# Two accumulation banks and a nine-slot ring in the expert stage of a hybrid decoder step

## The chip, the cores and the metric

The kernel runs on one core of one Trainium2 chip. The metric is device microseconds (us) for one execution. A profiled execution also gives a span, from the first to the last instruction, and times inside the span are counted from its start. Engines are named as the profile names them: PE is TensorE, PEld its weight loads, DVE is VectorE, ACT is ScalarE, POOL is GpSimd, SP is SyncE. Sixteen DMA engines move all data between HBM and SBUF.

## The reference

One decoder layer runs over 1024 prompt tokens and 32 sample tokens: a convolution, an RWKV recurrence, stick-breaking attention, an output projection, and then an expert layer ("peer"), in which each token picks 16 experts in each of 8 heads out of 16384:

```python
q = (xb @ w_query).reshape(T, PEER_HEADS, 2, PEER_DK // 2)
s = einsum('thcd,hcnd->thcn', q, sub_keys)
s1, i1 = top_k(s[:, :, 0], 16);  s2, i2 = top_k(s[:, :, 1], 16)
top_s, pos = top_k((s1[..., :, None] + s2[..., None, :]).reshape(T, 8, 256), 16)
e = take_along_axis(cand_i, pos);  gate = softmax(top_s)
act = gelu(einsum('thkd,td->thk', u_tab[e], xb))
y = einsum('thk,thkd->td', gate * act, v_tab[e])
```

The result is x + y, and one final RMSNorm follows. All arithmetic is float32.

## The kernel before

Projection, convolution, recurrence and the first attention block come first, and take about 1000 us. The rest is the function `peer`. It cuts the tokens into nine blocks (`NBLK`): eight of 128 prompt tokens and a last one that holds the 32 sample tokens. Each block has eight turns (`PH`, one per head), so there are 72 turns (`TURNS`).

**A turn of the expert layer.** The u row and the v row of an expert are stored joined, as one row of 2 x 1024 floats, 8 KB. A *pick* is one expert for each of the 128 tokens of a block, fetched by one indirect DMA of POOL (L1270): 128 rows, one to a partition, into one slot of the ring `uv` of `RING` slots. A turn of a prompt block has 16 picks. In the last block the 16 choices of the 32 tokens are spread over the 128 partitions, so a turn has four picks. In all there are 8 x 128 + 32 = 1056 picks. They are numbered m = 0, 1, 2, ... and use slot m % RING.

Picks are worked on in pairs (`GP` = 2), in this order:

1. POOL waits for the turn's expert numbers (written by DVE, L1320), then for `uv_free` to reach m - RING + 1, and issues the fetch.
2. DVE waits for the landing and takes the dot product of the u half with the token's row (L1537), one pick after the other.
3. ACT computes the gelu of the pair's two numbers (L1688), DVE multiplies by the gate (`weigh`, L1342), and ACT makes one diagonal matrix per pick, `diag` (L1696), and counts `diag_done`.
4. PE waits for both diagonals (L1891), and multiplies them with the v halves, adding into PSUM (L1901 for prompt blocks, L1895 for the last block). Its last matmul adds 2 to `uv_free`.

A prompt pair is eight matmuls of 64x64 weights and 512 columns. PE's array is cut into four tiles: row half r takes tokens r*64 to r*64+63, and column half c takes pick c of the pair. Bank `Y[r][j]` gets column half j of the output, with pick 0 in partitions 0 to 63 and pick 1 in partitions 64 to 127. So four banks are used, and each output is there in two parts. In the trace one float32 matmul shows as two records, so a prompt pair is 16 records. A pair of the last block is four matmuls (eight records), one after the other on one tile.

**The block's sum.** When a block's 128 picks are added, DVE adds the banks to the residual rows `x1` (`add_values`, L1345 to L1358): eight additions of 64x512 in two rounds, the second waiting for the first. This stands in DVE's order after the first pair of the next block. PE waits for it before it starts the next block's sums (L1886). ACT's final norm of the block waits for it too (L1569).

**Beside the turns.** DVE chooses the experts of turn t + 2 in four pieces while it works on turn t (`choose`; in the last block two pieces stand after each of the two pairs). PE computes the scores of turn t + 3 after a pair of turn t. The attention of later blocks, the attention of the sample tokens and the output projection of the next block are laid out by hand, one *beat* per pair, on PE, DVE, ACT and POOL. Each engine takes its instructions in this written order. POOL also fetches cache pages (L1250), and SP's queue loads weights, tiles and residuals.

**Memory.** The ring takes 8 KB per slot of each partition. Bass reserves a scratch for the descriptors that POOL writes, 16384 bytes of each partition as the kernel before builds it.

Of the kernel before, what the change touches and what calls it, by code (L numbers as in the profile page):

```python
# [11 lines left out]
ALU = mybir.AluOpType  # L12
# [4 lines left out]
D = 1024  # L17
# [3 lines left out]
NS = DB * DS  # L21
# [24 lines left out]
PH = 8  # L46
# [922 lines left out]

def peer(nc, io, sb):  # L970

    RING = 8
    GP = 2
    PAGES = 8
    HN = 2 * KEYS
# [7 lines left out]
    last = lambda b: b == NBLK - 1  # L983
# [4 lines left out]
    groups_of = lambda t: picks_of(t // PH) // GP  # L988
    after = lambda t: at_pick(t, picks_of(t // PH))
    rows = [slice(r * HT, (r + 1) * HT) for r in range(2)]  # L990
    SUMS = lambda b: 2 if last(b) else 8

    Z, LOGIT, SOFT, LATER, DIFF, OUT, KEEP = 0, 9, 10, 10, 12, 12, 21
    K_PAGES, V_PAGES = -4, 5
# [52 lines left out]
    with ExitStack() as ctx:  # L1047
# [3 lines left out]
        uv = t_("uv_rows", [P, RING, 2 * D])  # L1051
        h2, h2t, x1 = t_("p_h2", [P, 2, D]), t_("p_h2t", [P, DC, P]), t_("p_x1", [P, 2, D])
# [11 lines left out]
        diag = t_("diag", [P, 2 * GP, P])  # L1064
# [11 lines left out]
        zb, sa, sw = logit[:, 0, 0:NK * HQ], logit[:, 1, 0:NK * HQ], soft[:, 0, 0:NK * HQ]  # L1076
        suf = after_[:, :, :].rearrange("p h q -> p (h q)")[:, 0:NPG * HQ]
        ps = lambda name: ctx.enter_context(nc.psum_tensor(name, [P, 512], F32))
        Y = [[ps(f"peer_y{r}{n}") for n in range(2)] for r in range(2)]
        S, B = ps("peer_s"), [ps(f"beside{n}") for n in range(3)]  # L1080
        WK = [Y[0][0], Y[0][1], Y[1][0], Y[1][1]]
        const_in, close_in, key_in, wq_in = sem("p_const"), sem("p_close_in"), sem("p_key_in"), [sem(f"p_wq_in{n}") for n in range(2)]
        wk_done, wk_kept, eps_set = sem("wk_done"), sem("wk_kept"), sem("p_eps_set")
        uv_in = [sem(f"uv_in{n}") for n in range(RING)]
        dotted, uv_free = sem("dotted"), sem("uv_free")
        gelu_done, weights_done, diag_done = sem("gelu_done"), sem("weights_done"), sem("diag_done")
        score_done, score_kept, exps_done = sem("score_done"), sem("score_kept"), sem("exps_done")
        summed, y_ready, y_out = sem("p_summed"), sem("y_ready"), sem("y_out")
# [188 lines left out]
        def _(dve):  # L1277
# [67 lines left out]
            def add_values(b):  # L1345

                s = b % 2
                dve.wait_ge(uv_free, after(PH * b + PH - 1))
                dve.wait_ge(KV.sem, KV.at("x1", b))
                for c in range(1 if last(b) else 2):  # L1350
                    if c:
                        dve.wait_ge(summed, 8 * b + 4)
                    for r in range(1 if last(b) else 2):
                        at = slice(0, NS) if last(b) else rows[r]
                        of = slice(0, NS) if last(b) else rows[c]
                        for k in range(2):
                            half = slice(k * 512, (k + 1) * 512)
                            nc.vector.tensor_tensor(x1[at, s, half], x1[at, s, half], Y[r][k][of, :], ALU.add).then_inc(summed, 1)  # L1358

            def normalise(b):  # L1360

# [164 lines left out]
            for t in range(TURNS):  # L1526
                b, h = divmod(t, PH)
                if h == 0:
                    dve.wait_ge(KV.sem, KV.at("h2", b))
                for q in range(groups_of(t)):  # L1530
                    g = at_group(t, q)
                    for k in range(GP):
                        m = g * GP + k
# [22 lines left out]
        def _(act):  # L1556
# [9 lines left out]

            def norm(b):
                s, n = b % 2, rows_of(b)
                act.wait_ge(summed, 8 * b + SUMS(b))  # L1569
                F.did(nc.scalar.activation(h2[0:n, b % 2, :], x1[0:n, s, :], ACT.Square, accum_out=ssq[0:n, 0:1]), "ssq")  # L1570
                act.wait_ge(F.sem, F.at("ssq", b))
                F.did(nc.scalar.activation(rstd[0:n, :], ssq[0:n, 0:1], ACT.Sqrt, bias=sb.eps[0:n, 0:1], scale=1.0 / D), "root")
# [134 lines left out]
        def _(pe):  # L1707
# [175 lines left out]
            for t in range(TURNS):  # L1883
                b, h = divmod(t, PH)
                if h == 0 and b:
                    pe.wait_ge(summed, 8 * b)  # L1886
                for q in range(groups_of(t)):
                    for k in range(0, GP, 2):
                        m = at_group(t, q) * GP + k
                        begin, end = h == 0 and q == 0 and k == 0, h == PH - 1 and m + 2 == after(t)  # L1890
                        pe.wait_ge(diag_done, m + 2)  # L1891
                        if last(b):
                            for c in range(2):
                                for j in range(2):
                                    ins = nc.tensor.matmul(Y[0][j][0:NS, :], diag[:, (m + c) % (2 * GP), 0:NS],  # L1895
                                                           uv[:, (m + c) % RING, D + j * 512:D + (j + 1) * 512],
                                                           start=begin and c == 0, stop=end and c == 1)
                        else:
                            for j in range(2):
                                for c, r in ((0, 0), (0, 1), (1, 0), (1, 1)):  # L1900
                                    ins = nc.tensor.matmul(Y[r][j][rows[c], :], diag[rows[r], (m + c) % (2 * GP), rows[r]],  # L1901
                                                           uv[rows[r], (m + c) % RING, D + j * 512:D + (j + 1) * 512],
                                                           start=begin, stop=end)
                        ins.then_inc(uv_free, 2)
                    if q == (1 if groups_of(t) > 1 else 0) and t + LEAD + 1 < TURNS:
                        score(t + LEAD + 1)
                    if not last(b):
                        beside(b, h * groups_of(t) + q)
# [158 lines left out]
```

## Time and profile before

| | |
|---|---|
| median of 3 runs | 4056.25 us (4051.25 to 4056.88) |
| the profiled execution | 4055.63 us |
| its span | 4053.4 us, mean granted PE clock 0.846 |
| busy share of the span | PE 71%, DVE 66%, ACT 37%, POOL 34%, PEld 33% |
| DMA | 1248 MB, of which 1132.54 MB on POOL's queue |

Busy shares are means over stages that differ; what holds a stage is read from that stage. The first fetch of a pick is issued at 1007 us and the last at 4027 us. Times further down that are not marked otherwise are of the profiled execution.

### The profile page before, as it was taken

The numbers are of one execution on the slowest core, as the hardware profiler recorded it, in microseconds if no ns is written. First come the engines' busy times: TensorE is split into PE (matmuls) and PEld (weight loads), VectorE is DVE, ScalarE is ACT, GpSimd is POOL, SyncE is SP. The second block draws the span as 40 slices with busy tenths as digits, with TensorE's granted clock in tenths as the row PEclk, the third lists the DMA queues.
The fourth block names the chain that finished last, engine by engine and source line by source line (L and its number), as shares of the span: only waits on it lengthen the run. The fifth ranks groups of instructions, "written<-read, shape, count | busy, mean of one in ns | idle before, by whom it ended". The sixth has DMA issues, their size and how long they took to land.

```text
span 4053.4 us, 53311 instructions
## 1 busy us (share of the span) xinstructions
PE 2863.6 (71%) x18798; PEld 1350.9 (33%) x18798; DVE 2671.7 (66%) x6677; ACT 1485.9 (37%) x3026; POOL 1364.3 (34%) x1230
## 2 busy tenths in 40 slices
PE   6999777736676676667667676776768776667656
PEld 3545567614222232223223232332323332222211
DVE  1376233342867777877877787678768776777775
ACT  1121222113426334532743483267338422232222
POOL 0000000000443544454455345445434535454421
PEclk9999998868888788878888887888788888788877
DMA  2101100015999999999999999999999999999964
GB/s 81 39 26 59 58 1 0 2 46 183 404 417 399 411 417 411 405 407 415 410 391 416 411 385 413 417 400 402 414 412 401 390 417 413 402 417 416 410 239 162
DMA packets 225745, 1248.22 MB, mean 308 GB/s; under 512 B 33200, under 2 KB 62032, under 8 KB 90224
## 3 DMA queue, kind: packets, MB, share of 16 engines
q0 software_dynamic: 160256, 1132.54, 68.6%
q1 hardware_dynamic: 65264, 112.87, 7.8%
q8 instruction: 118, 1.93, 0.2%
q14 instruction: 107, 0.88, 0.1%
HBM read 1232.20 MB, written 13.11 MB: 307 GB/s over the span
## 4 chain that ended last, share of the span: by engine, by line
DMA 30%; DVE 16%; PE 14%; ACT 7%; issue 5%; POOL 4%; SPq 0%; DVEq 0%; ACTq 0%; POOLq 0%
DMA uv_rows<-in_peer_uv,expert 24%; PE peer_y L1901 9%; DVE uv_rows L1537 5%; DMA pages_ring<-out_k_new 5%; POOL uv_rows L1270 4%; PE peer_s L1715 2%; ACT L1688 2%; ACT diag L1696 2%; DMA w_out_rows<-in_w_out 1%; ACT L1634 1%; PE beside L1736 1%; DVE p_x L1358 1%; PE peer_y L1895 1%; DVE same L1316 1%; DVE same L1314 1%
## 5 line engine op out<-in xcount | busy, mean ns | idle before, releaser
L1901 PE MATMUL peer_y<-uv_rows,diag 64*64 64x512 f32 x8192 | 1275.8, 753 | 814.4 <-ACT diag L1696 778.0
L1270 POOL DMA_INDIRECT uv_rows<-in_peer_uv,expert x1056 | 1210.5, 1146 | 1735.7 <-PE peer_y L1901 1280.0
L1537 DVE CUSTOM_DVE_ANT_0 uv_rows<-uv_rows,p_h 128x1024 f32<-128x1024 f32 x1056 | 1275.4, 1223 | 504.8 <-DMA uv_rows<-in_peer_uv,expert 500.6
L1901 PEld LDWEIGHTS peer_y<-uv_rows,diag 64*64 64x64 f32 x8192 | 317.4, 160 | 1500.5 <-ACT diag L1696 979.4
L1696 ACT ACTIVATE diag<-p_ident,weights 128x128 f32<-128x128 f32 x1024 | 355.0, 394 | 499.7 <-DVE weights L1342 499.5
L1688 ACT ACTIVATE gelu<-hidden 128x2 f32<-128x2 f32 x528 | 107.4, 203 | 1134.0 <-DVE hidden L1537 1129.5
L523 PE MATMUL proj<-mix,w_in_tile 128*128 128x512 f32 x672 | 297.9, 602 | 18.3 <-DVE mix L332 18.3
L1715 PE MATMUL peer_s<-wk,p_h2t 128*128 128x256 f32 x1152 | 281.9, 400 | 2.3 <-ACT p_h2t L1587 1.3
L1715 PEld LDWEIGHTS peer_s<-wk,p_h2t 128*128 128x128 f32 x1152 | 223.4, 199 | 108.5 <-issue 77.1
L1688 ACT ACT_TABLE_LOAD x196 | 251.5, 1283 | 3.5
L633 POOL COPY v_c<-prc 128x192 f32 (+1 forms) x17 | 5.8, 343 | 638.1 <-POOLq L86 349.2
L523 PEld LDWEIGHTS proj<-mix,w_in_tile 128*128 128x128 f32 x672 | 127.8, 193 | 172.1 <-issue 153.2
L1342 DVE TENSOR_TENSOR weights<-gelu,p_gate 128x2 f32<-128x2 f32 x528 | 85.1, 161 | 132.6 <-ACT gelu L1688 123.8
L1895 PE MATMUL peer_y<-uv_rows,diag 128*32 128x512 f32 x128 | 84.2, 824 | 64.3 <-ACT diag L1696 56.2
L1811 PE MATMUL beside<-q_padded,pages_ring 128*128 128x256 f32 x216 | 70.6, 448 | 82.2 <-DMA pages_ring<-out_k_new 81.3
L1736 PE MATMUL beside<-w_out_rows,mix_block 128*128 128x512 f32 x180 | 89.9, 624 | 25.2 <-DMA w_out_rows<-in_w_out 24.9
L348 DVE TENSOR_TENSOR prc<-prc 128x1088 f32<-128x1088 f32 x11 | 14.2, 1289 | 121.8 <-ACT prc L217 121.8
L1565 ACT ACT_TABLE_LOAD x71 | 91.1, 1283 | 1.3
L212 ACT ACTIVATE prc<-proj 128x512 f32<-128x512 f32 x15 | 9.0, 597 | 223.3 <-PE proj_tails L523 223.3
L1537 DVE DVE_READ_ACCUMULATOR2_ANT hidden<- 128x1 f32 x1056 | 86.2, 82 | 0.0
L1811 PEld LDWEIGHTS beside<-q_padded,pages_ring 128*128 128x128 f32 x216 | 39.8, 208 | 133.8 <-issue 111.7
L1823 PE MATMUL beside<-soft,s_tri 128*128 128x512 f32 (+1 forms) x112 | 75.2, 760 | 8.1 <-DVE soft L1470 8.0
(317 smaller groups left out, 3989.4 us busy)
## 6 DMA issues: line engine op xcount, KB each, us to landing
w_out_rows<-in_w_out SPq DMA_DIRECT2D x72, 512.0 KB, 8.2
uv_rows<-in_peer_uv,expert POOLq DMA_INDIRECT x1056, 11.4
w_in_tile<-in_w_in SPq DMA_DIRECT2D x24, 512.0 KB, 3.8
uv_rows<-in_w_query SPq DMA_DIRECT2D x4, 2048.0 KB, 10.8
pages_ring<-out_k_new SPq DMA_DIRECT2D x36, 192.0 KB, 27.6
pages_ring<-out_v_new SPq DMA_DIRECT2D x36, 192.0 KB, 25.9
p_x<-in_x_rows SPq DMA_DIRECT2D x9, 512.0 KB, 7.9
mix<-in_xT SPq DMA_DIRECT2D x8, 528.0 KB, 6.9
```

Of the source, the lines that this page charges most:

```text
L523: last = nc.tensor.matmul(out, w[:, i % 3, c, :], h[:, c, lo:lo + size], start=c == 0, stop=c == DC - 1)
L1270: pool.indirect_dma_start(out=uv[:, m % RING, :], out_offset=None, in_=io["peer_uv"], in_offset=bass.IndirectOffsetOnAxis(ap=expert[:, t % ...
L1342: nc.vector.tensor_tensor(wgt[:, g % 2, :], gel[:, g % 2, :], gate[:, t % 4, q * GP:(q + 1) * GP], ALU.mult)\
L1537: nc.vector.tensor_tensor_reduce(out=uv[:, m % RING, 0:D], in0=uv[:, m % RING, 0:D], in1=h2[:, b % 2, :], scale=1.0, scalar=0.0, op0=ALU.m ...
L1565: nc.scalar.activation(expo[:, :], top[:, :], ACT.Exp, bias=neg[:, 0:1], accum_out=esum[:, 0:1]).then_inc(exps_done, 1)
L1688: nc.scalar.activation(gel[:, g % 2, :], hid[:, g % 2, :], ACT.Gelu_apprx_tanh).then_inc(gelu_done, 1)
L1696: nc.scalar.activation(diag[:, m % (2 * GP), 0:n], eye[:, 0:n], ACT.Copy, scale=wgt[:, g % 2, k:k + 1])\
L1715: ins = nc.tensor.matmul(S[:, 0:HN], h2t[:, c, :], wk[:, c, h * HN:(h + 1) * HN], start=c == 0, stop=c == DC - 1)
L1736: ins = nc.tensor.matmul(B[n][:, :], left[:, :], wo[:, c % 2, n * 512:(n + 1) * 512], start=c == 0, stop=c == DC - 1)
L1811: ins = nc.tensor.matmul(B[0][:, i * P:(i + 2) * P], page[:, kt % 4, h // 2 * P:(h // 2 + 1) * P], qpad[:, h:h + 2, :], start=True, stop=True)
L1895: ins = nc.tensor.matmul(Y[0][j][0:NS, :], diag[:, (m + c) % (2 * GP), 0:NS], uv[:, (m + c) % RING, D + j * 512:D + (j + 1) * 512], start= ...
L1901: ins = nc.tensor.matmul(Y[r][j][rows[c], :], diag[rows[r], (m + c) % (2 * GP), rows[r]], uv[rows[r], (m + c) % RING, D + j * 512:D + (j + ...
```

## The change

The change does four things.

- The ring `uv` has nine slots in place of eight. The descriptor scratch is built with 8192 bytes per partition, so the 8 KB of the ninth slot come from it. Everything else in SBUF keeps its size.
- The prompt sums use two banks, `Y[0]` and `Y[1]`. Row half r still takes the tokens of that half, but column half j of the array now takes column half j of the output. So the four tiles work on one pick, and bank `Y[r]` has output columns 0 to 511 in partitions 0 to 63 and columns 512 to 1023 in partitions 64 to 127. The matmuls are as many, of the same shape. The two banks that come free are used in the preparation of `wk` only.
- PE waits for one diagonal at a time, does one pick (four matmuls, or two in the last block), and adds 1 to `uv_free` after each pick.
- `add_values` makes four additions of 64x512 for a prompt block in place of eight, with no wait in between. The counts of `summed` follow.

```diff
-    RING = 8
+    RING = 9
...
-    SUMS = lambda b: 2 if last(b) else 8
+    SUMS = lambda b: 2 if last(b) else 4
...
-        Y = [[ps(f"peer_y{r}{n}") for n in range(2)] for r in range(2)]
+        Y = [ps(f"peer_y{r}") for r in range(2)]
         S, B = ps("peer_s"), [ps(f"beside{n}") for n in range(3)]
-        WK = [Y[0][0], Y[0][1], Y[1][0], Y[1][1]]
+        WK = [Y[0], Y[1], ps("wk_a"), ps("wk_b")]
...
-                for c in range(1 if last(b) else 2):
-                    if c:
-                        dve.wait_ge(summed, 8 * b + 4)
-                    for r in range(1 if last(b) else 2):
-                        at = slice(0, NS) if last(b) else rows[r]
-                        of = slice(0, NS) if last(b) else rows[c]
-                        for k in range(2):
-                            half = slice(k * 512, (k + 1) * 512)
-                            nc.vector.tensor_tensor(x1[at, s, half], x1[at, s, half], Y[r][k][of, :], ALU.add).then_inc(summed, 1)
+                for k in range(2):
+                    half = slice(k * 512, (k + 1) * 512)
+                    if last(b):
+                        nc.vector.tensor_tensor(x1[0:NS, s, half], x1[0:NS, s, half], Y[k][0:NS, :], ALU.add).then_inc(summed, 1)
+                    else:
+                        for r in range(2):
+                            nc.vector.tensor_tensor(x1[rows[r], s, half], x1[rows[r], s, half], Y[r][rows[k], :], ALU.add).then_inc(summed, 1)
...
-                    pe.wait_ge(summed, 8 * b)
+                    pe.wait_ge(summed, 4 * b)
                 for q in range(groups_of(t)):
-                    for k in range(0, GP, 2):
+                    for k in range(GP):
                         m = at_group(t, q) * GP + k
-                        begin, end = h == 0 and q == 0 and k == 0, h == PH - 1 and m + 2 == after(t)
-                        pe.wait_ge(diag_done, m + 2)
+                        begin, end = h == 0 and q == 0 and k == 0, h == PH - 1 and m + 1 == after(t)
+                        pe.wait_ge(diag_done, m + 1)
                         if last(b):
-                            for c in range(2):
-                                for j in range(2):
-                                    ins = nc.tensor.matmul(Y[0][j][0:NS, :], diag[:, (m + c) % (2 * GP), 0:NS],
-                                                           uv[:, (m + c) % RING, D + j * 512:D + (j + 1) * 512],
-                                                           start=begin and c == 0, stop=end and c == 1)
+                            for j in range(2):
+                                ins = nc.tensor.matmul(Y[j][0:NS, :], diag[:, m % (2 * GP), 0:NS],
+                                                       uv[:, m % RING, D + j * 512:D + (j + 1) * 512], start=begin, stop=end)
                         else:
-                            for j in range(2):
-                                for c, r in ((0, 0), (0, 1), (1, 0), (1, 1)):
-                                    ins = nc.tensor.matmul(Y[r][j][rows[c], :], diag[rows[r], (m + c) % (2 * GP), rows[r]],
-                                                           uv[rows[r], (m + c) % RING, D + j * 512:D + (j + 1) * 512],
-                                                           start=begin, stop=end)
-                        ins.then_inc(uv_free, 2)
+                            for r, j in ((0, 0), (1, 0), (0, 1), (1, 1)):
+                                ins = nc.tensor.matmul(Y[r][rows[j], :], diag[rows[r], m % (2 * GP), rows[r]],
+                                                       uv[rows[r], m % RING, D + j * 512:D + (j + 1) * 512], start=begin, stop=end)
+                        ins.then_inc(uv_free, 1)
...
-    nc = bacc.Bacc("TRN2", target_bir_lowering=False, num_devices=1)
+    nc = bacc.Bacc("TRN2", target_bir_lowering=False, num_devices=1, dynamic_dma_scratch_size=8192)
```

## Rows read from the trace of the kernel before

**Rows 1.** The page's 40 slices of the span: DMA busy tenths and GB/s.
```profile
DMA  2101100015999999999999999999999999999964
GB/s 81 39 26 59 58 1 0 2 46 183 404 417 399 411 417 411 405 407 415 410 391 416 411 385 413 417 400 402 414 412 401 390 417 413 402 417 416 410 239 162
```

**Rows 2.** Windows: the stage, a clean stretch, five of the 10 us stretches.
```profile
core 0: us, PE busy (x) PEld busy (x) DVE busy (x) ACT busy (x) POOL busy (x), PEclk, DMA share, GB/s
1030.00:3880.00 2850.00, 1968.98 (x11234) 800.64 (x11232) 2145.48 (x5542) 1233.66 (x2487) 1307.48 (x1148) 0.83 1.00 408
1500.00:1560.00 60.00, 48.06 (x231) 18.81 (x224) 38.91 (x100) 16.57 (x42) 23.41 (x22) 0.89 1.01 418
1060.00:1070.00 10.00, 9.51 (x56) 3.11 (x60) 9.79 (x25) 5.97 (x13) 4.19 (x3) 0.75 0.75 285
2040.00:2050.00 10.00, 9.44 (x67) 4.44 (x60) 7.84 (x21) 6.03 (x13) 6.53 (x5) 0.94 0.83 320
3180.00:3190.00 10.00, 9.09 (x68) 4.46 (x60) 8.51 (x26) 5.19 (x10) 5.58 (x5) 0.93 0.76 279
3870.00:3880.00 10.00, 3.69 (x16) 0.79 (x16) 9.30 (x35) 4.33 (x9) 4.48 (x4) 0.71 0.90 340
```

**Rows 3.** Waits, 1030 to 3880 us: total us, times, longest.
```profile
POOL uv_rows L1270 <- PE peer_y L1901: 1272.6, 380, 9.7
DVE uv_rows L1537 <- DMA uv_rows<-in_peer_uv,expert: 492.8, 437, 2.7
PE peer_y L1901 <- DVE p_x L1358: 35.0, 7, 5.6
```

**Rows 4.** DMA, whole span: POOL's queue, and its fetches, us to landing.
```profile
q0 software_dynamic: 160256, 1132.54, 68.6%
uv_rows<-in_peer_uv,expert POOLq DMA_INDIRECT x1056, 11.4
```

**Rows 5.** Timeline, 3068 to 3086 us, POOL's fetches and PE's pairs.
```profile
3073.22 1.06 POOL L1270 DMA_INDIRECT uv_rows<-in_peer_uv,expert  x1 [0.30 <-issue]
...
3077.26 3.69 PE L1901 MATMUL peer_y<-uv_rows,diag 64*64 64x512 f32 x16 [4.12 <-ACT diag L1696]
...
3081.80 1.60 POOL L1270 DMA_INDIRECT uv_rows<-in_peer_uv,expert  x1 [7.52 <-PE peer_y L1901]
...
3083.50 1.95 PE L1901 MATMUL peer_y<-uv_rows,diag 64*64 64x512 f32 x16
```

**Rows 6.** Lines by form, 1030 to 3880 us: busy, mean ns, idle before.
```profile
L1270 POOL DMA_INDIRECT uv_rows<-in_peer_uv,expert x1020 | 1169.6, 1147 | 1501.4 <-PE peer_y L1901 1272.6 <-issue 191.8 <-DVE cand L1300 22.7
L1696 ACT ACTIVATE diag<-p_ident,weights 128x128 f32<-128x128 f32 x1018 | 352.9, 394 | 497.5 <-DVE weights L1342 497.3 <-PE peer_y L1901 0.2
```

**Rows 7.** Chain that ended last, 3880 to 3890 us: start, us, what.
```profile
3881.59 1.28 DVE p_x L1358 x2
...
3884.25 0.57 issue
...
3885.54 1.30 DVE p_x L1358 x2
```

**Rows 8.** Timeline, 3918 to 3948 us, a turn of the last block.
```profile
3922.77 0.53 ACT L1696 ACTIVATE diag<-ident_groups,weights 128x32 f32<-128x32 f32 x2 [4.40 <-DVE weights L1342]
...
3923.36 6.33 PE L1895 MATMUL peer_y<-uv_rows,diag 128*32 128x512 f32 x8 [6.09 <-ACT diag L1696]
```

**Rows 9.** Timeline, 4018 to 4054 us, the last turn's fetches and dot products.
```profile
4025.61 0.94 POOL L1270 DMA_INDIRECT uv_rows<-in_peer_uv,expert  x1 [2.97 <-PE peer_y L1895]
...
4026.85 1.26 POOL L1270 DMA_INDIRECT uv_rows<-in_peer_uv,expert  x1 [0.30 <-issue]
...
4029.35 1.22 DVE L1537 CUSTOM_DVE_ANT_0 uv_rows<-uv_rows,p_h 128x1024 f32<-128x1024 f32 x1 [2.05 <-DMA uv_rows<-in_peer_uv,expert]
...
4034.18 1.22 DVE L1537 CUSTOM_DVE_ANT_0 uv_rows<-uv_rows,p_h 128x1024 f32<-128x1024 f32 x1 [3.17 <-DMA uv_rows<-in_peer_uv,expert]
...
4036.55 1.22 DVE L1537 CUSTOM_DVE_ANT_0 uv_rows<-uv_rows,p_h 128x1024 f32<-128x1024 f32 x1 [1.14 <-DMA uv_rows<-in_peer_uv,expert]
```

More of the change, by code:

```diff
@@ L1568, in norm @@
                 s, n = b % 2, rows_of(b)
-                act.wait_ge(summed, 8 * b + SUMS(b))
+                act.wait_ge(summed, 4 * b + SUMS(b))
                 F.did(nc.scalar.activation(h2[0:n, b % 2, :], x1[0:n, s, :], ACT.Square, accum_out=ssq[0:n, 0:1]), "ssq")
```

## The prediction, made before the changed kernel was run

> **What bounds the kernel now.** I read the slices of the page first [rows 1]. From slice 11 on, about 1030 us, until about 3880 us the DMA engines are busy nine tenths and more in every slice and move some 410 GB/s; ahead of that and behind it they are not. The reader is to see a plateau: this stage runs as fast as the rows of the expert table arrive. POOL's queue alone holds 68.6% of all the engines' time in the whole span [rows 4].
>
> Then I cut the stage into windows [rows 2]. As a whole it has a DMA share of 1.00 at 408 GB/s (407.7 as the mean of 285 stretches of 10 us). A clean stretch, 1500 to 1560 us, has 1.01 at 418. DVE is busy for 2145 of 2850 us there (0.75) and PE for 1969 (0.69): both have room. In 20 of the 285 stretches the DMA share is below 0.97, the first at 1060 us and the last at 3870 us; the first, the last and two others stand in the rows. These 20 have a mean of 330 GB/s, the other 265 one of 413.5. So the stage is DMA at its rate, with some twenty holes in it.
>
> The waits say who makes the holes [rows 3]. POOL waited for PE's sums 380 times, 1273 us in total and 9.7 us at the longest: the ring is nearly always full, and a fetch goes out when a slot comes free. DVE waited 493 us for landings: the consumer is normally ahead of the DMA. A fetch takes 11.4 us from issue to landing [rows 4], and one fetch is 128 x 8 KB = 1.049 MB, at 418 GB/s 2.51 us. So 11.4 / 2.51, some four and a half fetches, are in flight, and the other slots are landed and being worked on.
>
> One hole in full [rows 5]: POOL's last fetch is issued at 3073.2 us. PE's next pair waits 4.1 us for a diagonal, starts at 3077.3 and takes 3.69 us. Only at 3081.8 does POOL get a slot, 7.5 us after it was ready. By then what was queued has run out. A pair that comes without such a delay takes 1.95 us (the row at 3083.5).
>
> **What the holes cost.** 20 stretches of 10 us at 330.2 in place of 413.5 GB/s lose 200 x (1 - 330.2/413.5) = 40.3 us, 2.0 us each. The largest is the one at 3180 us: 10 x (1 - 279/413.5) = 3.25 us.
>
> **The ninth slot** keeps one more fetch queued when the consumer is late: 2.51 us of DMA work per hole. It needs no instruction. POOL's own fetch instruction is 1.15 us [rows 6] against 2.51 us per fetch of DMA, so POOL can fill it.
>
> **One pick at a time on PE.** The four matmuls of a pick end after half of the pair's time: the first slot comes free 0.98 us (of 1.95) to 1.85 us (of 3.69) sooner [rows 5]. PE also need not wait for the second diagonal, 0.39 us [rows 6]. Together about 1.3 us for the first slot and 0.4 us for the second. The cost is one more wait and one more count per pair on PE. The trace of before has no pair split in this way. From below the split costs nothing: the eight matmuls and their weight loads remain, and the four tiles follow each other in the same order (row half 0, 1, 0, 1 on column half 0, 0, 1, 1). From above, a split pair could take what the slowest full pair shown takes, 3.69 us. I take nothing, as the row at 1.95 is the one with the same work and no delay, and keep the upper end for a rival. PE waiting for the first diagonal of a pair has nothing new queued behind it; that wait is there now.
>
> So ring and early release cover 2.51 + 1.3 = 3.8 us per hole, more than the largest (3.25). What is not covered: the hole also gave the consumer time to catch up. DVE's work per fetch is 0.75 x 2.51 = 1.9 us, so it regains 0.6 us per fetch, and a lag of 2.5 us takes four fetches, 10 us, to heal. Of the 20 stretches some follow each other (3170 and 3180; 2030 and 2040). I take 85% of 40.3: **34 us**. Bounds: nothing, if the lag only moves on to the next hole, and 40.3, if all close.
>
> **The block's sum.** Eight additions and the wait in the middle lie on the path at the last block: from 3881.59 to 3886.84 is 5.25 us, of which 0.57 is the wait [rows 7]. Four additions of 0.65 are 2.6. DVE is not waiting for DMA there, so **2.6 us** are gained. At the seven other boundaries PE waits for the sum, 35 us [rows 3], 5 us each; there the same 2.6 us shorten holes that are counted above, and I add nothing.
>
> **The last block.** It is not held by DMA: the GB/s fall to 239 and 162 [rows 1]. Each turn runs in a circle: weights, diagonals, PE's sums, the next scores, their choice on DVE, weights again. PE's pair starts behind the second diagonal [rows 8], two of which take 0.53 us; now it starts after the first, 0.27 us sooner. Six turns close the circle: **1.6 us**.
>
> **The end.** The last two fetches wait for the ring: the one at 4025.61 waited 2.97 us for PE, and DVE waits for each landing, with dot products at 4029.35, 4034.18 and 4036.55 us [rows 9]. With nine slots the third fetch reuses a slot of a pair already summed, and the fourth the first of the pair being summed, about 2.6 us sooner. Landings then follow at 2.51 us: 4031.9 and 4034.4. The last dot product is **2.1 us** earlier, and all that follows.
>
> **The scratch.** Nothing in the trace of before shows POOL waiting for descriptor room. From below it costs nothing. From above it would hold POOL at eight fetches in flight or fewer; I take nothing and keep that as a rival.
>
> **Sum.** 34 + 2.6 + 1.6 + 2.1 = 40.3. The profiled execution took 4055.63 us, so 4015.3; the median of the runs is 0.6 us above it: **4016 us**.
>
> **A rule beside the rows.** The clean stretch moves 418 GB/s at a DMA share of 1.01 [rows 2]. The Trainium skill's HBM Reference (Access) says that a core that streams alone measures about 425 GB/s and is bounded by its 16 DMA engines; the trace agrees within 2%. By that figure the stage's 2850 x 407.7 = 1162 MB would take an estimated 2734 us, 116 us less than now.
>
> **The rivals.** *A, the lag moves on* (0.20): the ring hides one hole and the next is deeper. For it: two pairs of holes lie within 20 us of each other, and ACT and PE are as late as before. Against: DVE and PE have a quarter and more of their time free. A quarter to half of 40.3 comes back: 10 to 20, and 6.3 from the ends, 4029 to 4040 us.
>
> *B, the rate itself rises* (0.05): with more queued, all of the stage runs at the clean 418: 1162 MB in 2780 us, 70 us less, with 6.3 from the ends 3980. Against: in the 265 full stretches the engines' share is already 1.
>
> *C, the scratch holds no more than eight fetches* (0.06): the ninth slot does not help. Then early release alone covers at most 1.3 us of each hole: over the 20, 25 us, with 6.3 from the ends 4025; if it holds fewer than now, each slot lost deepens 20 holes by 2.51, 50 us: about 4100. 
>
> *D, slower* (0.06): the split pair drains the array between its two picks. At 3.69 us for each of 510 pairs PE gets 510 x 1.74 = 887 us more work, 2856 us in all, and with half of the 35 us that it waits for the block's sum the stage is 2874 us, 24 us longer than now: some 4074. It decides from about 1.3 us more per pair, where PE's share of the shortened stage passes 0.94. For it: no row has this order of banks and waits. Against: same tiles, same loads.
>
> *No change* (0.06): the holes stay, since some other wait makes them, and only the ends gain: 4049 us.
>
> **How the numbers follow.** The forecast has 0.57, its own range 4005 to 4029. 0.2% of the time, 8 us, is about what a measurement of this kernel can tell from no change. Faster: 0.57 + 0.20 + 0.05 and half of C, 0.85. Same: no change and a little of C, 0.07. Slower: D and the rest of C, 0.08. The range for 8 in 10 reaches over A and C's first half, and not to B or D: 4004 to 4045.
>
> **What would show it.** The DMA share at or above 0.98 in nearly all 10 us stretches, the stage's end some 34 us earlier; fetches landing after 13 to 14 us; half as many additions of the block's sum, at the same 0.68 us; PE's pairs at 1.95 us as two halves; the last two fetches without a wait for PE of 3 us. It is wrong if the holes remain with POOL still waiting for PE (A), if POOL's fetch instruction gets longer or landings stay at 11.4 us (C), or if PE's busy time in the stage grows (D).

## The result and the profile after

The changed kernel takes 4034.06 us (median of 9 runs, 4027.08 to 4042.88) where the kernel before takes 4052.04 (9 runs, 4039.76 to 4057.63): a ratio of 0.9958 [0.9945, 0.9972]. It is faster, by 0.42%. The forecast was 4016 us, a gain of 1.0%. The sign held. The time lies in the range for 8 in 10 (4004 to 4045), but outside the forecast's own (4005 to 4029) and in that of rival A. The size was less than half of what was forecast. (The nine runs of the kernel before have a median 4 us under that of the three from which the forecast started.) The profiled execution took 4034.06 us, its span is 4032.2 us and the mean granted PE clock 0.846, as before.

The slices of the page after, DMA tenths and GB/s, answer to [rows 1]:

```profile
DMA  2101100005999999999999999999999999999964
GB/s 81 40 26 59 59 1 0 1 30 184 408 419 412 417 412 411 408 412 415 406 403 414 410 384 416 419 409 405 417 412 405 377 418 414 418 415 416 410 250 168
```

The plateau is the same plateau. Some low slices rose (399 to 412, 391 to 403, 400 to 409), others did not (385 and 390 are now 384 and 377). Windows of the kernel after, with the columns of [rows 2]: the stage, the clean stretch, and four of the 10 us stretches that have a low DMA share.

```profile
1030.00:3860.00 2830.00, 1968.76 (x11224) 801.13 (x11222) 2125.84 (x5489) 1232.37 (x2483) 1313.01 (x1144) 0.83 1.01 410
1500.00:1560.00 60.00, 47.24 (x232) 18.52 (x231) 39.65 (x107) 16.91 (x44) 20.60 (x21) 0.91 1.01 418
...
2390.00:2400.00 10.00, 7.33 (x42) 3.15 (x42) 9.40 (x22) 9.64 (x18) 3.87 (x4) 0.83 0.89 343
2410.00:2420.00 10.00, 10.00 (x76) 4.27 (x74) 8.52 (x24) 5.20 (x10) 4.79 (x5) 1.00 0.86 315
3170.00:3180.00 10.00, 10.00 (x68) 4.66 (x60) 8.35 (x24) 4.50 (x11) 2.20 (x2) 0.89 0.72 292
3180.00:3190.00 10.00, 6.06 (x44) 1.75 (x36) 7.27 (x22) 5.64 (x11) 7.87 (x8) 0.83 0.82 296
```

Of 283 such stretches 9 are below 0.97, where 20 of 285 were. The holes at 1060 and 1280 us are gone. The one around 3180 us is as deep as ever. The full stretches are no faster: they have a mean of 412.7 GB/s, where those of before had 413.5.

Waits after, 1030 to 3860 us (total us, times, longest), beside [rows 3]:

```profile
POOL uv_rows L1270 <- PE peer_y L1896: 1285.2, 492, 9.4
DVE uv_rows L1535 <- DMA uv_rows<-in_peer_uv,expert: 500.9, 437, 3.0
PE peer_y L1896 <- DVE p_x L1356: 18.8, 7, 3.5
POOL pages_ring L1250 <- PE beside L1838: 6.7, 1, 6.7
```

POOL waits for PE more often and as long in total: slots come back one at a time. The last line is one wait of 6.7 us for the place of a cache page, not for a slot of the ring. The kernel before has that wait too, at 2.7 us (L1840 there is L1838 after), in a row that was not shown yet:

```profile
POOL pages_ring L1250 <- PE beside L1840: 2.7, 1, 2.7
```

POOL's queue and its fetches, beside [rows 4], and two groups of lines by form (busy, mean ns, idle before), beside [rows 6], the first with its row of the kernel before:

```profile
q0 software_dynamic: 160256, 1132.54, 68.8%
...
uv_rows<-in_peer_uv,expert POOLq DMA_INDIRECT x1056, 15.2
```

```profile
L1901 PE MATMUL peer_y<-uv_rows,diag 64*64 64x512 f32 x8160 | 1270.1, 753 | 797.2 <-ACT diag L1696 760.7 <-DVE p_x L1358 35.0
...
L1896 PE MATMUL peer_y<-uv_rows,diag 64*64 64x512 f32 x8144 | 1272.0, 755 | 775.9 <-ACT diag L1694 756.0 <-DVE p_x L1356 18.8
...
L1270 POOL DMA_INDIRECT uv_rows<-in_peer_uv,expert x1016 | 1172.5, 1154 | 1466.7 <-PE peer_y L1896 1285.2 <-issue 181.5
```

A fetch now lands after 15.2 us instead of 11.4, so more of them are queued. POOL's instruction stays at 1.15 us.

Timeline after, the sum of the last prompt block, the last turn's fetches, its last dot product and PE's last pair, beside [rows 7] and [rows 9], and ahead of them its first fetch:

```profile
1008.13 1.14 POOL L1270 DMA_INDIRECT uv_rows<-in_peer_uv,expert  x1 [105.78 <-DVE best L1293]
...
3869.05 2.83 DVE L1356 TENSOR_TENSOR p_x<-p_x,peer_y 64x512 f32<-64x512 f32 x4
```

```profile
4003.97 1.92 POOL L1270 DMA_INDIRECT uv_rows<-in_peer_uv,expert  x1 [18.32 <-DVE expert L1320]
...
4007.43 0.94 POOL L1270 DMA_INDIRECT uv_rows<-in_peer_uv,expert  x1 [0.30 <-PE peer_y L1892]
...
4008.68 0.94 POOL L1270 DMA_INDIRECT uv_rows<-in_peer_uv,expert  x1 [0.30 <-issue]
...
4018.55 1.23 DVE L1535 CUSTOM_DVE_ANT_0 uv_rows<-uv_rows,p_h 128x1024 f32<-128x1024 f32 x1 [1.14 <-DMA uv_rows<-in_peer_uv,expert]
...
4020.63 3.62 PE L1892 MATMUL peer_y<-uv_rows,diag 128*32 128x512 f32 x8 [0.71 <-ACT diag L1694]
```

Three rows of the kernel before are needed beside these and were not shown yet: its first fetch, the first fetch of its last turn, and PE's last pair.

```profile
1006.80 1.14 POOL L1270 DMA_INDIRECT uv_rows<-in_peer_uv,expert  x1 [105.68 <-DVE best L1293]
...
4019.47 1.92 POOL L1270 DMA_INDIRECT uv_rows<-in_peer_uv,expert  x1 [15.44 <-DVE expert L1320]
...
4038.84 6.61 PE L1895 MATMUL peer_y<-uv_rows,diag 128*32 128x512 f32 x8 [3.21 <-ACT diag L1696]
```

With these the whole difference of the two spans can be laid out.

| piece of the span | before | after | change | forecast |
|---|---|---|---|---|
| up to the first fetch | 1006.8 | 1008.1 | +1.3 | 0 |
| first fetch to the first addition of the last prompt block | 2874.8 | 2860.9 | -13.9 | -34 |
| the additions | 5.25 | 2.83 | -2.4 | -2.6 |
| from there to the first fetch of the last turn | 132.6 | 132.1 | -0.5 | -1.6 |
| that fetch to the last dot product | 17.1 | 14.6 | -2.5 | -2.1 |
| last dot product to the end | 16.9 | 13.7 | -3.2 | 0 |
| sum | 4053.4 | 4032.2 | -21.2 | -40.3 |

Behind the stage the forecast was 6.3 us and 8.6 came. Nearly all that is missing is in the stage itself: 13.9 us in place of 34.

### The profile page after: what moved, and what is told of

Same layout as the page of the kernel before. It is cut to its first block, busy times and chain, and to the rows that moved or that the text cites. A ratio compares the mean times of both kernels' runs of the same rounds, so it can differ in the third digit from the quotient of the medians.

```text
span 4032.2 us, 53279 instructions
## 1 busy us (share of the span) xinstructions
PE 2864.8 (71%) x18798; PEld 1353.8 (34%) x18798; DVE 2656.1 (66%) x6645; ACT 1486.0 (37%) x3026; POOL 1373.2 (34%) x1230
## 3 DMA queue, kind: packets, MB, share of 16 engines
q0 software_dynamic: 160256, 1132.54, 68.8%
## 4 chain that ended last, share of the span: by engine, by line
DMA 35%; DVE 15%; PE 13%; ACT 7%; issue 4%; POOL 2%; SPq 0%; DVEq 0%; POOLq 0%; ACTq 0%
DMA uv_rows<-in_peer_uv,expert 30%; PE peer_y L1896 7%; DVE uv_rows L1535 5%; DMA pages_ring<-out_k_new 5%; PE peer_s L1713 2%; POOL uv_rows L1270 2%; ACT L1686 1%; ACT diag L1694 1%; ACT L1632 1%; PE peer_y L1892 1%; DVE same L1316 1%; DVE same L1314 1%; DVE pick L1318 1%; PE beside L1734 1%; DVE weights L1342 1%
## 5 line engine op out<-in xcount | busy, mean ns | idle before, releaser
L1250 POOL DMA_INDIRECT pages_ring<-in_cache_k,page_rows x64 | 73.0, 1141 | 25.9 <-issue 19.2
## 6 DMA issues: line engine op xcount, KB each, us to landing
uv_rows<-in_peer_uv,expert POOLq DMA_INDIRECT x1056, 15.2
uv_rows<-in_w_query SPq DMA_DIRECT2D x4, 2048.0 KB, 10.2
```

## The experiments

**What was to be told apart.** My theory after the result: the ninth slot and the early release of a slot fill the same holes, so the second of them finds little left; and less was to be had than I had counted. Rivals: the halved scratch costs something that eats the gain; the split pair on PE does; another wait on POOL took the place of the old one; the consumers (ACT and DVE) are so busy late in each block that no ring helps there.

Idle time below is worked out from windows of 10 us: over the stretches with a DMA share under 0.97, 10 us x (1 - share / mean share of the others), summed. "Low stretches" gives their number and this sum. The stage is the time from the landing of the first turn's last pick to that of the last prompt pick; the windows end ahead of that landing. For the kernels before and after the sum of the sections above stands, with one stretch more, worth 1.1 and 0.8 us. The sets ran on several chips, each beside the kernel before, so kernels are compared by their ratios.

| kernel | median us (runs) | ratio to before | landing us | low stretches, idle us | stage us |
|---|---|---|---|---|---|
| before | 4052 to 4058 | 1 | 11.4 | 20, 26 | 2817.7 |
| scratch_only | 4055.07 (12) | 1.0005 [0.9991, 1.0019] | 11.5 | 19, 22 | 2821.7 |
| ring_only | 4039.27 (8) | 0.9955 [0.9940, 0.9971] | 13.8 | 13, 16 | 2806.6 |
| banks_only | 4036.20 (6) | 0.9951 [0.9933, 0.9969] | 11.9 | 6, 7 | 2803.9 |
| after | 4034.06 (9) | 0.9958 [0.9945, 0.9972] | 15.2 | 9, 11 | 2803.6 |
| four_adds_by_pairs | 4050.74 (12) | 0.9987 [0.9977, 0.9998] | 11.4 | 15, 20 | 2811.7 |
| pages_later | 4027.51 (6) | 0.9932 [0.9908, 0.9957] | 15.2 | 6, 4 | 2804.2 |
| pages_later_again | 4034.68 (5) | 0.9944 [0.9931, 0.9958] | 15.4 | 6, 6 | 2801.2 |
| eight_slots_pages_later | 4034.02 (6) | 0.9940 [0.9924, 0.9957] | 12.6 | 8, 6 | 2806.2 |
| ln_as_exp | 4022.41 (5) | 0.9920 [0.9905, 0.9936] | 15.8 | 5, 9 | 2800.6 |
| ln_as_exp_pages_later | 4030.75 (5) | 0.9936 [0.9922, 0.9949] | 15.8 | 6, 5 | 2800.5 |
| ring7 | 4060.23 (10) | 1.0006 [0.9995, 1.0018] | 10.2 | 19, 16 | 2830.7 |
| ring6 | 4226.69 (4) | 1.0424 [1.0407, 1.0441] | 8.9 | 76, 84 | 2989.3 |

**scratch_only**: the kernel before with only the scratch halved.

```diff
-    nc = bacc.Bacc("TRN2", target_bir_lowering=False, num_devices=1)
+    nc = bacc.Bacc("TRN2", target_bir_lowering=False, num_devices=1, dynamic_dma_scratch_size=8192)
```

> The kernel before with the descriptor scratch halved and nothing else. Theory 1 and the forecast: the same within 0.2%, fetch instruction of POOL at 1.15 us. Theory 2: slower by some 8 us, since the full stretches of the changed kernel move 0.3% less per us than those of before.

Nothing changed, within 0.2%, and fetches landed after 11.5 us. Halving the scratch costs nothing that shows with eight slots; with nine no kernel has the full scratch to set beside it. Rival C of the prediction, that the scratch holds no more than eight fetches, falls with the next run, in which the ninth slot works on the halved scratch.
**ring_only**: the kernel before with the nine slots and the halved scratch alone; sums, pairs and additions as before.

```diff
-    RING = 8
+    RING = 9
-    nc = bacc.Bacc("TRN2", target_bir_lowering=False, num_devices=1)
+    nc = bacc.Bacc("TRN2", target_bir_lowering=False, num_devices=1, dynamic_dma_scratch_size=8192)
```

> The kernel before with nine slots and the scratch of 8192 bytes; sums by pairs on four banks as before. The forecast's account of the holes (each lag is up to 3.3 us, one slot hides 2.5) gives some 32 us of the stage and 1 at the end, about 4020. Theory 1 (in the stretches with late attention the consumer is slower than the DMA for 50 us and more, so a slot only delays the hole): 9 to 13 us, all in the stage, 4040 to 4045, and the hole at the start of block 6 is deeper than before. Theory 2 (the halved scratch slows the transfers): no gain or a loss.

0.45% faster, close to theory 1. The slot works alone: landings go to 13.8 us, and six low stretches go (the one behind the landing not counted). At block boundaries they stay; PE still waits 35.7 us in all for the eight additions there. Windows of ring_only, three low stretches, the last just behind the last prompt landing:

```profile
3170.00:3180.00 10.00, 8.53 (x44) 4.24 (x48) 8.52 (x24) 5.64 (x11) 4.44 (x4) 0.83 0.85 297
3180.00:3190.00 10.00, 6.17 (x56) 2.00 (x52) 8.82 (x26) 6.12 (x13) 6.68 (x7) 0.93 0.70 248
3860.00:3870.00 10.00, 3.52 (x16) 0.80 (x16) 9.32 (x33) 4.15 (x9) 4.76 (x4) 0.83 0.75 288
```

**banks_only**: the changed kernel without the ninth slot.

```diff
-    RING = 9
+    RING = 8
-    nc = bacc.Bacc("TRN2", target_bir_lowering=False, num_devices=1, dynamic_dma_scratch_size=8192)
+    nc = bacc.Bacc("TRN2", target_bir_lowering=False, num_devices=1)
```

> The changed kernel with eight slots and the scratch of before: two banks, one pick at a time, four additions. The forecast's account (early release covers 1.3 us of each hole) gives some 21 us of the stage and 4 to 5 at the ends, about 4030. Theory 1: the stage gains 3 to 6 us, mostly at the block boundaries, and the part behind the last prompt landing some 6, so 4043 to 4047. Fetches land after some 12 us.

0.49% faster, with 7 us of idle left. The stage gained 13.8 us, where the forecast's account gave some 21 and theory 1 no more than 3 to 6, so both missed. Each half alone gives what both together give (0.45, 0.49 and 0.42%, one within the interval of the others). The two are substitutes: my sum had added them. The ninth slot on top lengthens the time to landing, from 11.9 to 15.2 us, and nothing else that shows.

**four_adds_by_pairs**: banks_only, but PE waits for both diagonals and frees both slots at the end of the pair. What is left of the change is the sum in four additions.

```diff
-                        pe.wait_ge(diag_done, m + 1)
+                        pe.wait_ge(diag_done, m - m % GP + GP)
...
-                        ins.then_inc(uv_free, 1)
+                        if k == GP - 1:
+                            ins.then_inc(uv_free, GP)
```

> Eight slots and the scratch of before, two banks and four additions, but PE waits for both diagonals and frees both slots at the end of the pair. If early release does the work in the middle of the blocks, the holes at the block boundaries go (1 us of idle engines each) and those some 275 us into a block stay: idle engines 18 to 21 us of the stage (28.9 before, 13.4 with early release), and the part behind the last prompt landing 179 to 181 us: 4043 to 4047. If the four additions do all of it, the same as two banks with early release, some 4036.

0.13% faster, at the edge of what these runs can tell from no change. The 20 us of idle are those expected if the early release does the work in the middle of the blocks; the time is 4 us above the 4043 to 4047 that went with them. PE's wait for the sum falls to 17.8 us, about as in the changed kernel, but the holes in the middle of a block stay. Windows of four_adds_by_pairs, then of banks_only, at the same three places:

```profile
1060.00:1070.00 10.00, 10.00 (x61) 2.97 (x54) 9.45 (x25) 5.95 (x11) 4.85 (x4) 0.80 0.73 276
1280.00:1290.00 10.00, 8.49 (x44) 2.60 (x44) 8.08 (x24) 9.38 (x18) 3.33 (x3) 0.71 0.73 279
2040.00:2050.00 10.00, 10.00 (x63) 4.77 (x56) 8.03 (x21) 5.47 (x11) 6.04 (x6) 0.82 0.81 296
```

```profile
1060.00:1070.00 10.00, 4.98 (x18) 1.55 (x19) 8.96 (x22) 8.16 (x15) 3.33 (x3) 0.66 1.01 397
1280.00:1290.00 10.00, 6.66 (x28) 2.05 (x32) 9.40 (x25) 9.65 (x17) 1.96 (x2) 0.66 1.01 407
2040.00:2050.00 10.00, 10.00 (x66) 5.21 (x59) 7.99 (x21) 5.44 (x11) 6.22 (x6) 0.87 0.96 353
```

The early release closes what the additions do not: shares of 0.73, 0.73 and 0.81 become 1.01, 1.01 and 0.96. It is the larger part of banks_only.

**pages_later**: the changed kernel, with the key pages of the sample attention fetched two beats later (K_PAGES, which sets POOL's place for L1250).

```diff
-    K_PAGES, V_PAGES = -4, 5
+    K_PAGES, V_PAGES = -2, 5
```

> The changed kernel with the key pages of each sample sequence fetched two beats later in POOL's order. Theory 3 (with nine slots POOL runs further ahead of PE, reaches the key page whose slot the attention of block 7 still uses, and all row fetches stand behind it): the hole of 4.5 us at the start of block 6 goes, 3 to 5 us faster than the changed kernel, and the wait of a page fetch for PE (6.7 us) is gone. If that wait only stands where PE's lag would make POOL wait anyway, the time is the same as the changed kernel's.

It tests the wait for a page. Timeline of the changed kernel, POOL, at the hole of 3180 us:

```profile
3171.09 1.05 POOL L1270 DMA_INDIRECT uv_rows<-in_peer_uv,expert  x1 [1.38 <-PE peer_y L1896]
3178.86 1.26 POOL L1250 DMA_INDIRECT pages_ring<-in_cache_k,page_rows  x1 [6.71 <-PE beside L1838]
3180.42 1.31 POOL L1270 DMA_INDIRECT uv_rows<-in_peer_uv,expert  x1 [0.30 <-issue]
3182.03 0.95 POOL L1270 DMA_INDIRECT uv_rows<-in_peer_uv,expert  x1 [0.30 <-issue]
```

POOL works in its written order. It comes to a page fetch whose place in `pages_ring` PE's attention still reads; it waits 6.7 us, and every row fetch waits behind it, though slots are free (the next two go out with no wait for PE). The sooner slots come free, the earlier POOL gets there and the longer it stands: 2.7 us in the kernel before, 4.4 in ring_only, 5.4 in banks_only, 6.7 in the changed kernel. Before, the fetches at the hole of 3180 us waited for slots (5.2 and 5.5 us), and the page wait came behind it, at 3191 us. With the pages two beats later the same stretches of pages_later are full:

```profile
3170.00:3180.00 10.00, 8.06 (x56) 4.40 (x56) 8.46 (x26) 5.02 (x10) 6.95 (x8) 1.00 1.00 385
3180.00:3190.00 10.00, 4.84 (x40) 1.38 (x44) 9.34 (x25) 6.74 (x14) 7.87 (x8) 0.88 1.01 415
```

The hole's cause is shown; a weaker one stays ahead of it (0.92 at 3160 us). Its worth in time is not: the two sets of runs gave 0.9932 and 0.9944, their intervals meet that of the changed kernel, and the stage is 0.6 us longer in one profile and 2.4 us shorter in the other. The six runs of the first set lie in two groups some 16 us apart (4018 to 4020 and 4035 to 4039), so their median says little.

**pages_later_again**: the same kernel as pages_later.

> The kernel whose key pages are fetched two beats later, once more, since its six runs lay in two groups 18 us apart. If the gain over the changed kernel is real (one hole of 4.5 us and what follows it): ratio to before 0.993 to 0.995, below the changed kernel's 0.9958. If the first six were a lucky draw: 0.9955 to 0.9965.

0.9944: in both sets it beats the kernel before; that it beats the changed kernel is not shown, since the intervals meet.

**eight_slots_pages_later**: banks_only with the key pages two beats later.

```diff
-    K_PAGES, V_PAGES = -4, 5
+    K_PAGES, V_PAGES = -2, 5
```

> Two banks, early release, eight slots, key pages two beats later. If the ninth slot is worth something once no page fetch stands in its way, this has more idle engines than the 8.8 us of nine slots with the pages later, some 11 to 13, and is 2 to 4 us slower than that; if the slot is redundant beside early release, the same time and the same idle share, some 9 us.

0.9940, and 6 us of idle: with the page wait gone too, eight slots do what nine do.

**ring7 and ring6**: the changed kernel with seven and with six slots (default scratch).

```diff
-    RING = 9
+    RING = 7
```

> The changed kernel with seven slots and the scratch of before. The forecast's account (a slot is 2.5 us at each of some 20 holes) has each slot worth 30 to 50 us, so slower than eight slots by that much, about 4075. If lags beyond what eight slots with early release cover are rare, a slot is worth little and the price grows only as slots go: 15 to 30 us slower than eight slots, 4050 to 4065, idle engines 30 to 45 us.

> The same with six slots. Some 15 us of consumer work per fetch leave no more than a fetch or two in flight at times: idle engines over 100 us, 4130 to 4250. This gives the curve of the price of a slot: large from six to seven, less from seven to eight, and what eight to nine showed.

The price of a slot, all with the early release and the four additions: from six to seven 166 us, from seven to eight 24, from eight to nine nothing that shows. Seven slots with both take the time of eight without them (1.0006): together they are worth one slot. Both times lie in the ranges expected for a slot of little worth, but not the idle time: 16 us at seven slots (30 to 45 expected) and 84 at six (over 100). Most of what these kernels lose is not idle engines: their other stretches move 409.5 and 399.3 GB/s at a DMA share of 1.01 and 1.00, and with seven slots the stage is 13 us longer than before at 9 us less of idle, counted alike. Windows of the clean stretch, ring7 and then ring6:

```profile
1500.00:1560.00 60.00, 44.65 (x231) 16.96 (x230) 39.66 (x105) 15.89 (x43) 23.41 (x22) 0.91 1.01 412
```

```profile
1500.00:1560.00 60.00, 46.58 (x262) 21.16 (x264) 37.29 (x98) 12.64 (x38) 22.95 (x20) 0.87 0.97 382
```

Before, with eight slots, and after, with nine, this stretch has 418 GB/s [rows 2]; with seven it has 412, with six 382.

**ln_as_exp and ln_as_exp_pages_later**: the changed kernel, and pages_later, with the Ln of the attention's soft step replaced by Exp. The attention's weights are then not those of the reference; ACT loses a table load of 1.28 us ahead of each of these steps.

```diff
-                AA.did(nc.scalar.activation(x, x, ACT.Ln, bias=1.0), "ln")
+                AA.did(nc.scalar.activation(x, x, ACT.Exp, bias=1.0), "ln")
```

> The changed kernel, with the Ln of the attention's soft step replaced by Exp, so that ScalarE needs no change of its function table for it; the attention's weights are then not those of the reference. Theory 'overload': the holes that nine slots leave stand where the attention makes ScalarE and VectorE too busy to catch up (ScalarE 0.85 busy from 1980 to 2050 us and 0.87 from 2300 to 2410, with a GB/s of 393 and 395 there). Of the 15 table loads of 1.28 us outside the gelu line in that first stretch some 5 to 10 go, 6 to 13 us of ScalarE's 59, and those holes close: GB/s there above 405, the stage some 5 us shorter, ratio to before about 0.9945. Rival 'no slot is free for another reason': the holes stay, GB/s there below 398, ratio 0.996 as for the changed kernel.

> The same replacement of Ln by Exp (the attention's weights are not those of the reference), on the kernel whose key pages are fetched two beats later. Theory 'overload': both known causes of the holes left are gone, so nearly every 10 us stretch has a DMA share of 0.98 and more, the stage is 8 to 10 us shorter than in the changed kernel, ratio about 0.991 to 0.993. The clean rate of 413 GB/s in the full stretches stays: the stage cannot get under some 2793 us. Rival: holes closed here only open others, ratio 0.9955.

Windows, 2300 to 2410 us: the changed kernel, ln_as_exp, ln_as_exp_pages_later.

```profile
2300.00:2410.00 110.00, 86.83 (x471) 36.04 (x472) 91.00 (x226) 95.84 (x143) 41.93 (x38) 0.85 1.00 395
```

```profile
2300.00:2410.00 110.00, 85.79 (x508) 36.77 (x507) 93.82 (x233) 81.90 (x131) 44.84 (x40) 0.89 0.99 394
```

```profile
2300.00:2410.00 110.00, 84.07 (x484) 35.45 (x486) 92.56 (x232) 84.16 (x136) 45.14 (x38) 0.91 1.00 401
```

ACT loses 12 to 14 us of work there and the rate stays at 394 or goes to 401: "overload" missed its 405. The stage is some 3 us shorter in both (2800.5), no more than two runs of pages_later differ by. That the profiled execution of ln_as_exp gained more as a whole comes from ahead of the stage: its first fetch is at 997.9 us, 10 us earlier than in the changed kernel, and 7 of these 10 are there at 895 us already, before any line that was edited; I don't take it as an effect of the edit. So overload is at best a small part, and what holds the stretches that stay low at 2030, 2390 and 2410 us remains open; in the last two POOL waits for PE, 5.0 us until 2397 and 4.3 us until 2415. The view of the DMA packets says what such a stretch has instead. The changed kernel, 2300 to 2410 us, then 1500 to 1560 us:

```profile
DMA packets 8227, 43.43 MB, mean 395 GB/s; under 512 B 810, under 2 KB 2916, under 8 KB 3300
```

```profile
DMA packets 3871, 25.07 MB, mean 418 GB/s; under 512 B 429, under 2 KB 429, under 8 KB 1197
```

67 packets under 2 KB for each MB against 17, and fewer GB/s at nearly the same DMA share (1.00 and 1.01). For most of that stretch the engines are not waiting for a fetch. That the small packets cause the lower rate is a guess from these lines, not shown: the kernel before has 86 of them for each MB in the same 110 us and moves 397 GB/s, no less.

## Why the prediction missed its size

**The step that failed is "What the holes cost", with the 85% taken of it.** The mechanism held: more depth and earlier slots close holes, and the stage gets shorter. The term was 34 us and measured 13.9.

- *The base was counted in the wrong unit.* I multiplied 200 us by the missing GB/s, 1 - 330/413.5, and got 40.3. But a slot can only fill time in which the engines are idle. The same 20 stretches have a mean DMA share of 0.879 where the others have 1.013, so 200 x (1 - 0.879/1.013) is 26 us; 85% of that is 22. The shares stand in the same windows, beside the GB/s: at 2040 us 0.83 and 320 [rows 2], a fifth of the bytes missing and rather less of the time. POOL's queue shows the same from the other end: 68.6% of 4053.4 us [rows 4] and 68.8% of 4032.2 us are 2781 and 2774 us, so the engines' time for the same bytes hardly changed (0.2%). Why a byte takes longer beside a hole I have not tested. This account is rough, and argued rather than shown: scratch_only has 4 us less of idle than the kernel before, counted alike, and a stage 4 us longer, and with seven and six slots POOL's queue holds the engines for 2798 and 2865 us, for the same bytes, so there the idle time alone does not give the loss.
- *The parts were added.* I gave the slot 2.51 us and the early release 1.3 us of the same hole and let them sum to more than the largest. The runs show substitutes: the idle falls from 26 us to 16 by the slot, to 7 by the banks with the early release, and to 11 by both.
- *A wait took the place of a wait.* The largest hole, at 3180 us, stayed by another cause: the page fetch in POOL's order. I had asked what is late next on PE, DVE and ACT, and not in the queue of the very engine that the change lets run ahead, though its wait of 2.7 us stood in the trace of before. The stretches at 3170 and 3180 us hold 4.8 of the 11 us of idle that are left.

Rival A spoke of the lag that moves on. Its time (4029 to 4040) is what came, a third of 40.3 from the stage, and its sign, POOL still waiting for PE, is there at 2390 and 2410 us. But nearly half of what is left stands behind the page fetch, and eight slots with the early release do what nine do, so I take it for a part of the reason and not the main one.

In the kernels that have 4 to 6 us of idle left the stage is 2800 to 2806 us. So closing nearly all holes yields 11 to 17 us of it, and no kernel here came near 34.

**What held.** The additions gained 2.4 us (forecast 2.6). The last fetches no longer wait for PE (0.30 us in place of 2.97), and the last dot product gained 2.5 (2.1). Fetches land later (15.2; 13 to 14 forecast). PE's split pairs cost nothing: 755 ns a matmul record against the 753 of before, so rival D falls. The full stretches became no faster, so rival B falls too. POOL's fetch kept its 1.15 us.

**What was off and small.** The last block's turns gained 0.5 us, not 1.6. PE does start sooner: 0.59 us after ACT begins the two diagonals before (3922.77 to 3923.36), 0.38 after (3896.05 to 3896.43). That is 0.21 us of the 0.27 counted for a turn, and where the rest of six turns went was not traced. And 3.2 us came at the very end that I had not forecast (below).

## What to carry to other kernels

Price a hole in a transfer-bound stage by the idle share of the DMA engines as well as by the missing GB/s. Here 40 us were missing by the one count and 26 by the other, and no edit that deepened the queue brought back more than 17. Then look at the rate of the full stretches too: with seven and six slots it fell, and idle time alone missed that. A buffer slot and an earlier release of a slot bought the same thing here: do the one that is free (four additions and a count per pick, without a byte of memory), measure, and only then spend memory on the other. When an engine may run further ahead, read its own written order for the next thing that it will have to wait for.

## What the runs showed beside this

PE's last pair, the same eight records, took 6.61 us before and 3.62 after. Windows of just these pairs, before and after (the last columns are PE's granted clock, DMA share, GB/s):

```profile
4038.80:4045.50 6.70, 6.61 (x8) 1.24 (x8) 0.01 (x1) 0.00 (x0) 0.00 (x0) 0.54 0.00 1
```

```profile
4020.60:4024.30 3.70, 3.62 (x8) 0.80 (x8) 0.01 (x1) 0.18 (x1) 0.00 (x0) 1.00 0.01 2
```

Before, PE had been idle for 3.21 us and the granted clock was 0.54, near the lower of its two levels (1.2 GHz); after, it had been idle for 0.71 us and kept the upper (2.4 GHz). The other profiles line up: an idle time of 0.40 (pages_later), 1.02 (pages_later_again), 1.07 (ring_only) and 1.48 us (ring7) gave 3.62 us, one of 2.42 (scratch_only) and 2.88 (four_adds_by_pairs) gave 5.17 and 5.20, at a granted clock of 0.70. So fetching the last picks earlier seems to have paid twice: 2.5 us in landings and 3.0 us in the clock of the sum behind them. It is read from these profiles; no run was made for it alone.
